# Another order of 156 weight entries in the stream, and the input in one transfer

## The edit

`MIX` is another string of the same 156 letters with the same counts. The constants of `plan()` differ (`T_ISSUE` is new, `T_ADA` prices a panel of the first 32 entries), which also moves small tasks to other steps. The input comes in one transfer of 48 KB rows ahead of entry 1, where it had come in two of 24 KB rows ahead of entries 2 and 3; its squares, their sum and the normalisation stand one step earlier.

```diff
--- before.py
+++ after.py
@@ -59,11 +59,11 @@
 KC = ENTRY // PW
 
 
-MIX = "vnnnvnvvnvnnnwnvwvnnnnwnvwvnnvwvnvvwnvwvvnwnvnnwvvvvwvwvvnvwvnvnwwwvvvnnvnwvvvnnvnvnnwnwvvwvvwvnnwvvnnvvwvvnvwvwnvnnwnnvnvvwvnwnvvwnvnwvvvvnnnvnwwwnnvnv"
-
-T_MIB = 3.06
-T_LANDING = 2.0
-T_HIGH, T_LOW, T_PANEL = 0.66, 0.72, 1.9
+MIX = "vnvnvnvnnwvnnnnwvnnnnwvnnwnnvwwvvvnvvwvvvnvwvvnnwvvvwnvnvwwvvvnwvvnnwnvwvvnvnwnvnwvnvnvnvwwvvnwvvvnwvvnnnwvvwwvvvnnnvvnvnnnnwwvvvnvwvnnwnvnwvvwvnwvvnnnw"
+
+T_MIB = 3.08
+T_ISSUE, T_LANDING = 2.5, 3.0
+T_HIGH, T_LOW, T_PANEL, T_ADA = 0.66, 0.72, 1.9, 2.9
 T_WIDE = 4.4
 T_WHOLE = 3.45
 T_VEC = 2.37
@@ -134,11 +134,9 @@
 
 
 
-SQUARE_STEPS = {2 + q: range(PT * q, PT * q + PT) for q in range(4)}
-SUM_STEP, ROOT_STEP, NORM_STEP = 6, 6, 7
-SPREAD_STEP, SILU_STEP = 6, 6
-X_STEPS = {2: 0, 3: 1}
-HALF = KT // 2
+SQUARE_STEPS = {1 + q: range(PT * q, PT * q + PT) for q in range(4)}
+SUM_STEP, NORM_STEP = 5, 6
+X_STEP = 1
 SQUARES = 3
 NORM_AT = [NORM_STEP + k * (2 * D // PW * KT // KC - NORM_STEP - 1) // KT for k in range(KT)]
 ORDER = stream_order()
@@ -287,7 +285,7 @@
         kind, p, c = entry
         what, j, n = PANELS[p] if kind == "panel" else ("", 0, 0)
 
-        dma = max([dma] + [freed[e] for e in SLOT[entry][2]]) + T_MIB * width(entry) / ENTRY
+        dma = max([dma] + [freed[e] + T_ISSUE for e in SLOT[entry][2]]) + T_MIB * width(entry) / ENTRY
         landed = dma + T_LANDING
         u = len(unit_high)
         for eng in ("act", "dve", "pe"):
@@ -317,7 +315,7 @@
             if kind == "ada_v" and eng == "dve":
                 clock["dve"] = freed[entry] = max(clock["dve"], landed) + T_VEC
             elif kind == "panel" and eng == "pe":
-                clock["pe"] = max(clock["pe"], landed) + (T_WHOLE if (what, j) == ("xb", 1) else T_PANEL * width(entry) / ENTRY)
+                clock["pe"] = max(clock["pe"], landed) + (T_WHOLE if (what, j) == ("xb", 1) else T_ADA if what == "ada" else T_PANEL * width(entry) / ENTRY)
             if kind != "ada_v" and eng == "pe":
                 freed[entry] = clock["pe"]
             at[eng] = s
@@ -513,7 +511,7 @@
         prm_landed, const_landed, own_landed = sem("prm_landed"), sem("const_landed"), sem("own_landed")
         counts_landed, counts_spread, counts_out, own_copied = sem("counts_landed"), sem("counts_spread"), sem("counts_out"), sem("own_copied")
         c_row_landed, c_row_spread, c_row_ready = sem("c_row_landed"), sem("c_row_spread"), sem("c_row_ready")
-        x_landed = [sem(f"x_landed{s}") for s in range(2)]
+        x_landed = sem("x_landed")
         gate_w_landed, out_stored = sem("gate_w_landed"), (sem("out_stored0"), sem("out_stored1"))
         act_chain, dve_chain = sem("act_chain"), sem("dve_chain")
         hi_done, lo_done, wide_used = sem("hi_done"), sem("lo_done"), sem("wide_used")
@@ -563,10 +561,8 @@
             sp.dma_start(c_row[0:1, :], c_row_in).then_inc(c_row_landed, 16)
             nbig = nsmall = 0
             for n, entry in enumerate(ORDER):
-                if n in X_STEPS:
-                    q = X_STEPS[n]
-                    part = slice(HALF * q, HALF * q + HALF)
-                    sp.dma_start(x_all[:, part, :], x_all_in[:, part, :]).then_inc(x_landed[q], 16)
+                if n == X_STEP:
+                    sp.dma_start(x_all[:, :, :], x_all_in).then_inc(x_landed, 16)
                 if n == 2:
                     sp.dma_start(const[:, :], const_in[:, 0:C_COUNT]).then_inc(const_landed, 16)
                     sp.dma_start(counts_flat[0:1, :], const_in[0:1, C_COUNT:NCONST]).then_inc(counts_landed, 16)
@@ -983,7 +979,7 @@
             def squares_of(ks):
 
                 for k in ks:
-                    act.wait_ge(x_landed[k // HALF], 16)
+                    act.wait_ge(x_landed, 16)
                     if k >= SQUARES:
                         act.wait_ge(squares_added, k - SQUARES + 1)
                     act.activation(squares[:, k % SQUARES, :], x_all[:, k, :], ACT.Square).then_inc(squared, 1)
@@ -1338,8 +1334,8 @@
             dve.tensor_scalar(c2[:, :], poly, 1e-20, -RGLRU_C / 2, ALU.max, ALU.mult).then_inc(c2_ready, 1)
             for s, (entry, _, _, tasks) in enumerate(STEPS):
                 if s in SQUARE_STEPS:
-                    q = s - 2
-                    dve.wait_ge(x_landed[PT * q // HALF], 16)
+                    q = s - 1
+                    dve.wait_ge(x_landed, 16)
                     dve.tensor_copy(x_own[:, PT * q:PT * q + PT, :], x_all[:, PT * q:PT * q + PT, bass.ds(first_token, OWN)]).then_inc(own_copied, 1)
                     add_squares(SQUARE_STEPS[s])
                 if s == SUM_STEP:
```

## What the kernel has to compute

```python
mod = silu_c @ w_ada + b_ada                  # 2048 x 12288
u = modulate(rms_norm(x, norm1_g), sh1, sc1)
xa, ya, xb, xc, gl = split(u @ w_in)          # 2048 x 9216
h_f, h_b = bidir_rglru(xa, ...)               # needs all tokens and the context
lru_out = ((h_f + h_b) * gelu(ya)) @ w_lru_out
pool_out = multiscale_pool(xb, ...)
four_out = fourier_mix(xc, w_fourier)
merged = g_lru * lru_out + g_pool * pool_out + g_four * four_out
x = x + g1 * (merged @ w_out)
x = x + g2 * swiglu(modulate(rms_norm(x, norm2_g), sh2, sc2), w_ffn_in, w_ffn_out)
out = rms_norm(x, norm_f_g)
```

## The kernel as it stood

| | before |
|---|---|
| median of 3 runs | 1070.09 us |
| profiled execution: its time, span of its slowest core | 1068.62 us, 1066.8 us |
| spans of the eight cores | 1060.0 to 1066.8 us |
| granted TensorE clock of the cores | 0.896 to 0.945 |
| busy: PE, PEld, DVE, ACT | 78%, 38%, 36%, 28% |

### Profiler output for the unedited kernel

How to read it: one execution, slowest core, us unless ns; L and a number is a source line. 1 busy time by engine, 2 the same in 40 slices (tenths; PEclk the granted TensorE clock), 3 DMA queues, 4 the chain that set the end, 5 groups by cost and what they waited for, 6 DMA issues and landing times.

```text
span 1066.8 us, 9848 instructions; the slowest of 8 cores (1060.0 to 1066.8 us)
## 1 busy us (share of the span) xinstructions
PE 837.3 (78%) x3778; PEld 405.8 (38%) x3778; DVE 379.0 (36%) x565; ACT 296.4 (28%) x468; POOL 0.2 (0%) x4
## 2 busy tenths in 40 slices
PE   2599979998897988797974788977767776766766
PEld 0245525665663645464521343322222222212222
DVE  2642267666896877766603112000000000000001
ACT  2521136345446655562644101100000000000000
POOL 0000000000000000000000000000000000000000
PEclk8799978877788998898998898998999999999999
DMA  9999999999999999999999999999999999999996
GB/s 294 335 340 346 332 340 340 335 337 334 319 344 331 339 329 343 315 333 346 327 342 339 344 340 333 339 340 337 342 342 336 333 341 342 335 338 338 340 329 221
DMA packets 53907, 355.15 MB, mean 333 GB/s; under 512 B 5988, under 2 KB 6629, under 8 KB 12773
## 3 DMA queue, kind: packets, MB, share of 16 engines
q1 hardware_dynamic: 52422, 352.17, 97.5%
q10 hardware_dynamic: 1440, 2.36, 0.7%
HBM read 353.98 MB, written 0.52 MB: 332 GB/s over the span
## 4 chain that ended last, share of the span: by engine, by line
DMA 63%; PE 20%; DVE 10%; issue 3%; ACT 2%; SPq 1%; DVEq 0%; ACTq 0%
DMA w_raw<-in_stream 36%; DMA late_raw<-in_stream 23%; PE bank L649 10%; DMA w_raw<-in_small 4%; DVE w_raw L1082 3%; PE bank L684 2%; PE bank L705 1%; PE bank L685 1%; PE bank L687 1%; PE bank L795 1%; DVE xcv_even L1179 1%; PE bank L726 1%; PE bank L783 1%; DVE w_lo L1074 1%; DVE lb L1190 1%
## 5 line engine op out<-in xcount | busy, mean ns | idle before, releaser
L1082 DVE SCALAR_TENSOR_TENSOR w_raw<-w_raw,c_row 128x2048 f32<-128x2048 f32 x64 | 145.4, 2286 | 68.4 <-DMA w_raw<-in_stream 68.3
L857 ACT ACTIVATE turned<-bank 128x512 f32<-128x512 f32 x66 | 39.4, 598 | 463.5 <-PE bank L649 389.9
L649 PE MATMUL bank<-late_raw,v_f 128*64 128x512 f32 x392 | 95.6, 612 | 43.7 <-DMA late_raw<-in_stream 30.9
L684 PE MATMUL bank<-u_hi,w_hi 128*128 128x512 f32 (+1 forms) x256 | 99.0, 387 | 32.6 <-DVE w_lo L1074 16.6
L649 PE MATMUL bank<-w_raw,own_u 128*64 128x512 f32 x424 | 110.4, 656 | 17.7 <-DMA w_raw<-in_stream 12.1
L649 PE MATMUL bank<-w_raw,v_f 128*64 128x512 f32 x312 | 78.5, 627 | 24.2 <-DMA w_raw<-in_stream 12.9
L1129 DVE TENSOR_TENSOR hid<-silu_f,bank 128x256 f32<-128x256 f32 x11 | 4.6, 422 | 258.2 <-PE bank L705 258.2
L649 PE MATMUL bank<-w_raw,c_cols 128*64 128x512 f32 x256 | 67.4, 663 | 29.9 <-DMA w_raw<-in_stream 29.9
L685 PE MATMUL bank<-u_lo,w_hi 128*128 128x512 f32 (+1 forms) x256 | 89.6, 369 | 0.0
L705 PEld LDWEIGHTS bank<-const,turned 128*128 128x128 f32 x512 | 64.8, 198 | 48.7 <-issue 48.3
L684 PEld LDWEIGHTS bank<-u_hi,w_hi 128*128 128x128 f32 x256 | 54.9, 214 | 61.8 <-DVE w_lo L1074 21.3
(11 more groups left out here) (188 smaller groups left out, 808.2 us busy)
## 6 DMA issues: line engine op xcount, KB each, us to landing
w_raw<-in_stream SPq DMA_DIRECT2D x225, 1024.0 KB, 12.1
late_raw<-in_stream SPq DMA_DIRECT2D x94, 1024.0 KB, 9.4
w_raw<-in_small SPq DMA_DIRECT2D x36, 256.0 KB, 13.7
x_all<-in_x_all SPq DMA_DIRECT2D x2, 3072.0 KB, 25.7
gate_w<-in_gate_weights ACTq DMA_DIRECT2D x8, 256.0 KB, 9.0
late_raw<-in_stream SPq DMA_DIRECT2D x1, 512.0 KB, 7.7
late_raw<-in_stream SPq DMA_DIRECT2D x2, 256.0 KB, 7.9
const<-in_const SPq DMA_DIRECT2D x1, 420.0 KB, 20.1
```

The costliest lines, as they stand in the source:

```text
L649: ins = pe.matmul(bank[half, p % 2, :], rows, raw(entry, i * PW, PW), start=k < 2, stop=k >= last_k - 1)
L684: pe.matmul(bank[:, b, 0:z - a], high, u_hi[:, k, a:z], start=k == 0, stop=False)
L857: act.activation(turned[:, p % 2, :], bank[:, p % 2, :], ACT.Copy).then_inc(evacuated, 1)
L1082: dve.scalar_tensor_tensor(src, src, 1.0, c_row[:, :], ALU.mult, ALU.mult, accum_out=mod2[:, a - G1, t:t + 1]).then_inc(ada_v_done, 1)
```

## Expected

The prediction took the stream of weights, 355.15 MB at a mean of 333 GB/s, to bound the kernel. From 1070.1 us it took 1.5 us for the mixer's order and 0.5 us for the input: 1068 us, range 1062 to 1076.

## Timing with the edit

The edit cost 1.1% of the run time.

The change made the kernel slower: 1082.28 us against 1068.66 us (medians of 6 runs each), a ratio of 1.0114 with a 95% interval of 1.0096 to 1.0132; the two medians as they stand give 1.0127, inside the interval. The profiled execution took 1080.91 us, its slowest core spans 1079.0 us, and the eight cores lie between 1073.0 and 1079.0 us. Every core is later, and the granted clocks, 0.906 to 0.942, lie within the range of before.

A forecast was written before the change was run, and what follows sets the result against it.

The forecast's parts named there:

- the squares start no earlier: Start of the kernel: 7 MB ahead of the transfer's end take 22 us, so the input's squares begin no earlier than 22.1 us.
- the normalisation is a few us earlier: Start of the kernel: squares running without the pause for the second half bring the input's normalisation forward a few us.
- the 0.5 us which the DMA engines idle from 27 to 53 us: Start of the kernel: DMA share already 0.98, so the input's part can return at most 0.02 x 26 = 0.5 us.
- The landing, worked out from bytes as 22 us: Input transfer at the start: 7 x 1.05 MB at 333 GB/s until its end, 22 us.
- The pause for the second half: Input's squares at the start: waiting for the input's second half would go; no separate size given.
- The bound on the gain: Whole kernel: same bytes and arithmetic, so only DMA time without a transfer can be won back or added.
- A gain of 1.5 us: Mixer: a perfect order is worth some 3 us, new dips probably cost half as much; net -1.5 us.
- the tail behind the mixer: End of the kernel, behind the mixer: claimed untouched by the change, with no term in the sum.
- The old dips: Mixer, DMA share 0.96: 2.1 us lost from 427 to 480 us and 1.0 us from 267 to 293 us.
- The rival that was named: Mixer: bunched vector entries leave SyncE no free slot, a dozen dips, 22 us, 1092 us; slower by over 2%: 3%.

## Review

### Why the prediction was wrong

The forecast was 1068 us, 0.1 to 0.2% faster, within 1062 to 1076 us. The kernel took 1082.3 us, 1.14% slower (0.96 to 1.32%).

**The main cause.** The input in one 6 MB transfer ahead of entry 1, with the constants behind it, holds up TensorE, whose releases of ring slots let the stream of weights go on there, until the ring of seven slots runs dry. From 60 to 76 us the DMA engines had no transfer for 11.3 us. With the input's part of the change alone, on the old order, the ratio was 1.0128 (1.0073 to 1.0183; 1.0095 by the lower two of its four executions), and there too the stream was dry, for 10.1 us; with the new order, the new plan and even the earlier step, but the input in two halves, it was 1.0010 (0.9982 to 1.0038), with no dry stretch from 60 to 76 us.

**The step that failed.** The prediction said that the squares start no earlier but run without a pause, that "the normalisation is a few us earlier", and that this can only return part of the 0.5 us which the DMA engines idle from 27 to 53 us. It timed the input's own landing and nothing else in the queue. The landing, worked out from bytes as 22 us, was 27.7 us, so that the first square started 5.7 us later than before and not at the same time. And the 420 KB of constants, issued right ahead of entry 2, were now behind the whole input instead of its first half, 3 MB more. VectorE, which must read them before its first addition, began its additions at 35.5 us instead of 25.5. The pause for the second half did go, as the prediction had it: from there to the reduction behind the last addition VectorE took 16.9 us instead of 22.7. But that gives back only 6 of the 10 us. The reduction started at 52.3 instead of 48.2 us and the reciprocal of the normalisation at 60.2 instead of 53.1 us: 7 us later, not a few earlier. Moving only the constants ahead of the input took the ratio from 1.0114 to 1.0054, 6.4 us; the stream was then dry for 0.0 to 7.1 us over the eight cores, 2.3 us on average, instead of 7.8 to 11.3, 10.3 us on average. That the constants had landed at 33.1 us and, with this one exchange, by 10.9 us, shows a queue worked through in the order of issue. The Trainium skill says the same in "DMA: Bandwidth & Descriptors", section "Queues, rings and completion order": on each DMA engine the descriptors are consumed in ring order; the trace agrees.

**How 4 us at VectorE became 11 us at the stream.** ScalarE has three buffers for squares and copies out the first panel's result behind its 16th square, so TensorE idled from 44.5 to 50.8 us. The granted clock then fell to 0.50, the lower of its two levels, 1.2 GHz, and the work behind the wait, up to the next entry, took 16.6 us; in it the spreading of the vector `c` over the partitions took 7.16 us where it had taken 3.67. With six useless multiplications in the idle stretch the same work took 11.0 us and the dry time fell to 5.2 us on the slowest core and 4.5 to 7.4 us over all, ratio 1.0080 (1.0055 to 1.0105). The Trainium skill's "TensorE: Matmul & The Clock Gate", section "Part 1: The HAM clock gate", has the half rate as the default that activity lifts; the fall behind the idle stretch, and its absence until 56 us in the run with the filling, agree with it. The clock of 0.50 from 60 to 68 us, where TensorE was busy for 7.69 of 8 us, does not, and its cause stays open. And since the sums stand one step earlier, one entry fewer is released ahead of them: with the step put back the stream ran dry at 64 us instead of 62 and for 6.9 us. These parts overlap: each of the three (the constants' place, the idle stretch, the earlier step) was taken out alone, and each alone removes 4 to 6 us of the 11.3 on the slowest core.

**The bound on the gain was right, the bound on the loss was missing.** "It can only win back time in which the DMA engines had no transfer, or add such time" held: 11.3 us of new idle time, 4.0 us at 620 us, 3 us won back, against 12.2 us between the spans. The prediction priced only what the start could return, 0.5 us, and put at nothing what it could lose. A share of 0.98 does not say how much later the releases may come before it breaks. In the kernel before, TensorE took its seventh entry at 56.9 us; after, the sixth, at 67.4 us.

**The order of the mixer.** A gain of 1.5 us was forecast, with the tail behind the mixer untouched. The old dips did go, some 3 us on the slowest core. But the last quarter of the last head of the recurrence stands at entry 183, where it stood at 178, and in the tail TensorE waits 24.1 us instead of 11.9 for the recurrence; the stream, which has 16 slots there, ran dry for 4.0 us on the slowest core and 0.3 to 2.3 us on the others. So the tail was not untouched. With the order and the plan alone the ratio was 1.0039 (1.0011 to 1.0067), and 1.0010 with the early step beside them: nothing won. How much of this is the string and how much the small tasks that the new durations moved was not tried apart.

**The rival that was named** had vector entries bunched so that VectorE holds the slots, a dozen small dips. None appeared on the slowest core; a vector entry takes 2287 ns as before. The slower side came from one long gap at the start, where the prediction had looked only for a gain of 0.5 us.

### What to carry to other kernels

When a large transfer moves ahead in a queue, list everything that was issued behind its new place and ahead of its old one, and find who reads each: a small table that an in-order engine needs first can cost more than the large transfer gains. In a kernel bound by a ring-fed stream, price a delay by the time at which the ring is empty, and not by the busy share of the DMA engines, which says nothing of the slack. And an idle stretch of TensorE can cost twice, once for itself and once for the work behind it at the lower clock, here 16.6 us instead of 11.0.

### What the runs showed of the hardware

- With the 420 KB of constants ahead of the 6 MB of input in the same queue they landed 8.7 us after their issue, behind 3 MB of it 20.1 us, behind all of it 30.1 us; the input itself took 28.8 us behind the constants and 25.7 us ahead of them.
- Behind the idle stretch of 6.3 us the granted clock stayed at 0.50 through the whole block, up to 68 us, although the turn, the sums and the spreading of c follow each other there with waits of 1.44 us at most. The spreading of `c`, eight records, took 7.16 us at 0.50, 3.67 us at full clock and 4.84 to 5.94 us on the slowest cores of runs where the clock changed within it.
- A wait of the same length ahead of the turn did not always end in the same clock: with the constants ahead of the input, core 2 waited 2.3 us and had a granted clock of 1.00 from 48 to 56 us, core 1 waited 2.3 us and had 0.50.
